# Attention sums of a windowed-attention block: high and low part of V in one stationary operand, three accumulators, gating on Pool

## The edit

- `vh` and `vl`, each padded with zero columns, become one operand `vhl`: for each kv head its 64 columns hold V's high part and the other 64 its low part. Each head then has two products (with `pth` and with `ptl`) in a bank of its own (4 and 5), and the meta keys have one in bank 3.
- The scores' eight tiles lie in banks 0 to 2 instead of 0 to 3, with a new order, and one wait (`s_side`) between two products that share bank 2; the maxima are two reductions instead of one.
- ScalarE copies the low rows of banks 4 and 5 to `osum` between the two heads' exponentials of the next chunk; VectorE adds bank 3 and then the high rows of banks 4 and 5; Pool multiplies `osum` into the gates. The factor 0.5 goes into V.
- VectorE's trailing sums move from the start of the following chunk to the end of the own chunk, ahead of the adds.
- TensorE's wait for the gating moves from ahead of the transposes to behind the first 512 tokens of the next projection block.

Declarations, initial memsets and the renaming of `vh` on ScalarE are left out of the diff, as are most lines of context.

```diff
...
@@ -148,6 +150,8 @@
         PTB, PTM = (SPARE, OB), PB[0]
+        XB, MB = (OB, SPARE), 3
@@ -218,7 +223,7 @@
         def score_tile(u, kv):
-            return ps[:, 2 * kv + u // 2, u % 2 * KEYS:u % 2 * KEYS + KEYS]
+            return ps[:, kv, u * KEYS:u * KEYS + KEYS] if u < 3 else ps[:, 2, kv * KEYS:kv * KEYS + KEYS]
@@ -397,14 +402,18 @@
                 gp.memset(ubuf[:, 0:PRE - META], 0.0).then_inc(u_halo, 1)
-                with pool.Fori(0, NCH // 2) as pair:
-                    for slot in range(2):
-                        n = NCH * h + 2 * pair + slot
-                        c = 2 * pair + slot
-                        settle(pool)
-                        pool.wait_ge(s_done, n + CREDIT)
-                        gp.tensor_copy(kw[:, META + CH * slot:META + CH * slot + CH], qk[:, c, 0, :]).then_inc(ks_in, 1)
+                def window_keys(c):
+                    pool.wait_ge(s_done, NCH * h + c + CREDIT)
+                    gp.tensor_copy(kw[:, META + CH * (c % 2):META + CH * (c % 2) + CH], qk[:, c, 0, :]).then_inc(ks_in, 1)
+                window_keys(0)
+                for c in range(NCH):
+                    if c + 1 < NCH:
+                        window_keys(c + 1)
+                    pool.wait_ge(o_sum, 2 * (NCH * h + c + 1))
+                    gslice = gates[:, 0:HT, c * CH:c * CH + CH]
+                    gp.tensor_tensor(gslice, osum[:, :].rearrange("p (j t) -> p j t", t=CH), gslice, ALU.mult).then_inc(o_gate, 1)
@@ -585,11 +594,11 @@
                 act.wait_ge(v_t, h + 1)
-                sc.activation(vtok[:, :, :].rearrange("p m f -> p (m f)"), ps[:, 0:2, :].rearrange("p b n -> p (b n)"), ACT.Copy).then_inc(v_tok, 1)
+                sc.activation(vtok[:, :, :].rearrange("p m f -> p (m f)"), ps[:, 0:2, :].rearrange("p b n -> p (b n)"), ACT.Copy, scale=0.5).then_inc(v_tok, 1)
                 if h == 0:
                     act.wait_ge(vm_t, 1)
-                    sc.activation(vmeta[0:32, :], ps[0:32, SPARE, 0:P], ACT.Copy)
-                    sc.activation(vmeta[32:64, :], ps[0:32, SPARE, 0:P], ACT.Copy).then_inc(vm_hi, 1)
+                    sc.activation(vmeta[0:32, :], ps[0:32, SPARE, 0:P], ACT.Copy, scale=0.5)
+                    sc.activation(vmeta[32:64, :], ps[0:32, SPARE, 0:P], ACT.Copy, scale=0.5).then_inc(vm_hi, 1)
@@ -604,7 +613,14 @@
                         tanh(use_a(h, 3 + 2 * j), tb)
-                def exponents(n):
+                def low_sums(n):
+                    act.wait_ge(o_done, n + 1 + CREDIT)
+                    act.wait_ge(o_gate, n + CREDIT)
+                    sc.activation(osum[0:HD, :], ps[HD:P, XB[0], :], ACT.Copy)
+                    sc.activation(osum[HD:P, :], ps[0:HD, XB[1], :], ACT.Copy).then_inc(o_low, 1)
+                def exponents(n, between=None):
@@ -616,6 +632,8 @@
                         i.then_inc(s_exp, 1)
+                        if kv == 0 and between is not None:
+                            low_sums(between)
@@ -849,7 +868,7 @@
                     dve.wait_ge(vm_hi, 1)
-                    ve.tensor_tensor(vmeta[64:96, :], ps[0:32, SPARE, 0:P], vmeta[0:32, :].bitcast(F32), ALU.subtract).then_inc(vm_done, 1)
+                    ve.scalar_tensor_tensor(vmeta[64:96, :], ps[0:32, SPARE, 0:P], 0.5, vmeta[0:32, :].bitcast(F32), ALU.mult, ALU.subtract).then_inc(vm_done, 1)
@@ -867,12 +886,14 @@
                         for kv in range(2):
-                            empty = ps[:, 2 * kv:2 * kv + 2, 0:2 * KEYS].rearrange("p b (w s) -> p b w s", w=2)[:, :, :, CH + META * kv:2 * CH + META * kv]
-                            ve.tensor_scalar(empty, empty, cst[:, 6:7], None, ALU.add).then_inc(s_mask, 1)
-                        dve.wait_ge(s_mask, 2)
-                    scores = ps[:, 0:4, 0:2 * KEYS].rearrange("p b (w s) -> p b w s", w=2)
-                    ve.tensor_reduce(mx, scores, AXX, ALU.max).then_inc(s_max, 1)
-                    dve.wait_ge(s_max, n + 1)
+                            cols = slice(CH + META * kv, 2 * CH + META * kv)
+                            for empty in (ps[:, kv, 0:3 * KEYS].rearrange("p (w s) -> p w s", s=KEYS)[:, :, cols], score_tile(3, kv)[:, cols]):
+                                ve.tensor_scalar(empty, empty, cst[:, 6:7], None, ALU.add).then_inc(s_mask, 1)
+                        dve.wait_ge(s_mask, 4)
+                    by_head = mx.rearrange("p (k u) -> p k u", u=4)
+                    ve.tensor_reduce(by_head[:, :, 0:3], ps[:, 0:2, 0:3 * KEYS].rearrange("p k (u s) -> p k u s", s=KEYS), AXX, ALU.max).then_inc(s_max, 1)
+                    ve.tensor_reduce(by_head[:, :, 3], ps[:, 2, 0:2 * KEYS].rearrange("p (k s) -> p k s", s=KEYS), AXX, ALU.max).then_inc(s_max, 1)
+                    dve.wait_ge(s_max, 2 * n + 2)
@@ -883,23 +904,6 @@
                         n = NCH * h + 4 * g + sub
-                        if sub in (1, 2):
-                            ut = PT * h + 2 * g + sub - 1
-                            dve.wait_ge(u_in, 2 * ut + 2)
-                            if h == 0:
-                                dve.wait_ge(m_ev, 2 + ut + 1)
-                            hold()
-                            ve.tensor_tensor_scan(wsum[:, :], ubuf[:, META:PRE + TOK], ubuf[:, bass.ds(META - (2 << g), META + TOK)], 0.0,
-                                                  ALU.add, ALU.subtract).then_inc(u_sum, 1)
-                            dve.wait_ge(u_sum, ut + 1)
-                            if sub == 1:
-                                dve.wait_ge(p_gate, PT * h + 2 * g)
-                            ve.scalar_tensor_tensor(pooled[:, sub - 1, :], wsum[:, META:META + TOK], cst[:, bass.ds(2 + g, 1)],
-                                                    ubuf[:, PRE:PRE + TOK], ALU.mult, ALU.subtract).then_inc(u_pool, 1)
-                            if h == 0:
-                                ve.tensor_copy(halo[:, 2 * g + sub - 1, :], ubuf[:, TOK + PRE - META:TOK + PRE]).then_inc(u_halo, 1)
@@ -925,8 +929,8 @@
                         dve.wait_ge(vw_hi, n + 1)
-                        ve.tensor_tensor(vl[lo_p:hi_p, 0:4:3, :], vtok[lo_p:hi_p, 2 * g + sub // 2, :].rearrange("p (k d) -> p k d", k=2),
-                                         vh[lo_p:hi_p, 0:4:3, :].bitcast(F32), ALU.subtract).then_inc(vw_lo, 1)
+                        ve.tensor_tensor(vhl[lo_p:hi_p, 1:3, :], vtok[lo_p:hi_p, 2 * g + sub // 2, :].rearrange("p (k d) -> p k d", k=2),
+                                         vhl[lo_p:hi_p, 0:4:3, :].bitcast(F32), ALU.subtract).then_inc(vw_lo, 1)
@@ -937,9 +941,6 @@
                         gate_tile(1)
-                        dve.wait_ge(o_done, n + 1 + CREDIT)
-                        gslice = gates[:, 0:HT, bass.ds((4 * g + sub) * CH, CH)]
-                        ve.scalar_tensor_tensor(gslice, ps[:, OB, :].rearrange("p (j t) -> p j t", t=CH), 0.5, gslice, ALU.mult, ALU.mult).then_inc(o_gate, 1)
@@ -947,6 +948,29 @@
                                                     gates[:, HT + i, :], ALU.mult, ALU.mult).then_inc(p_gate, 1)
+                        else:
+                            ut = PT * h + 2 * g + sub
+                            dve.wait_ge(u_in, 2 * ut + 2)
+                            if h == 0:
+                                dve.wait_ge(m_ev, 2 + ut + 1)
+                            hold()
+                            ve.tensor_tensor_scan(wsum[:, :], ubuf[:, META:PRE + TOK], ubuf[:, bass.ds(META - (2 << g), META + TOK)], 0.0,
+                                                  ALU.add, ALU.subtract).then_inc(u_sum, 1)
+                            dve.wait_ge(u_sum, ut + 1)
+                            if sub == 0:
+                                dve.wait_ge(p_gate, PT * h + 2 * g)
+                            ve.scalar_tensor_tensor(pooled[:, sub, :], wsum[:, META:META + TOK], cst[:, bass.ds(2 + g, 1)],
+                                                    ubuf[:, PRE:PRE + TOK], ALU.mult, ALU.subtract).then_inc(u_pool, 1)
+                            if h == 0:
+                                ve.tensor_copy(halo[:, 2 * g + sub, :], ubuf[:, TOK + PRE - META:TOK + PRE]).then_inc(u_halo, 1)
+                        dve.wait_ge(o_low, n + 1)
+                        ve.tensor_tensor(osum[:, :], ps[:, MB, :], osum[:, :], ALU.add).then_inc(o_meta, 1)
+                        dve.wait_ge(o_meta, n + 1)
+                        for kv in range(2):
+                            own = slice(HD * kv, HD * kv + HD)
+                            ve.tensor_tensor(osum[own, :], ps[own, XB[kv], :], osum[own, :], ALU.add).then_inc(o_sum, 1)
@@ -1176,12 +1200,17 @@
                     pe.wait_ge(ks_in, n + 1)
-                    for u in range(4):
-                        for kv in range(2):
+                    for a, b in ((0, 3), (1, 0), (2, 1), (3, 2)):
+                        for u, kv in ((a, 0), (b, 1)):
                             rows_kv = slice(kv * HD, kv * HD + HD)
                             window = slice(META * (1 - kv), META * (1 - kv) + KEYS)
```

(32 more changed lines are left out.)

## The computation

```python
z = rms_norm(h, norm_gain)
q, k, v, g_attn, u_pool, g_pool = split(z @ w_in)     # 1024, 128, 128, 1024, 1024, 1024 columns
q, k = rotary(q), rotary(k)                           # 16 query heads, 2 kv heads, 64 wide
# chunks of 64 tokens: keys are the 16 meta tokens, the chunk before, the own chunk
s = (q_c . k_win) / 8
m = max(max(s), sink)
p = exp(s - m) / (sum(exp(s - m)) + exp(sink - m))
o_attn = p . v_win
o_pool = trailing_means(u_pool) - u_pool, times w_pool, times pool_scale
h = h + concat(silu(g_attn) * o_attn, silu(g_pool) * o_pool) @ w_out
y = rms_norm(h, final_norm_gain)
```

## The kernel as it stood

| what | value |
|---|---|
| time, median of 3 runs | 1319.69 us (1319.02 to 1320.92) |
| profiled execution: its own time / its span | 1318.68 us / 1317.0 us |
| granted TensorE clock, mean | 0.999 |
| busy share PE / DVE / ACT / POOL | 99% / 56% / 40% / 8% |
| chain that ended last, PE's share | 97% |
| DMA | 109.90 MB, mean 83 GB/s |

### One profiled run, no edit

One profiled execution on the slowest core, in us unless ns is written; L12 is line 12 of the kernel. 1 busy time (PEld: TensorE's weight loads), 2 busy tenths in 40 slices (PEclk: granted clock), 3 DMA queues, 4 the chain that ended last, 5 costly groups with the idle time before them and its releaser, 6 DMA issues.

```text
span 1317.0 us, 17759 instructions
## 1 busy us (share of the span) xinstructions
PE 1304.1 (99%) x6437; PEld 1078.3 (82%) x6437; DVE 731.6 (56%) x1029; ACT 529.0 (40%) x1202; POOL 109.0 (8%) x130
## 2 busy tenths in 40 slices
PE   9999999999999999999999999999999999999997
PEld 9788888888888888888887888888888888888886
DVE  6644443576767674346456535356766767533634
ACT  7532222344444443225345222225444445322423
POOL 2122121100000001000001212120000000000000
PEclk9999999999999999999999999999999999999999
DMA  9511101000000005434532211110011011333452
GB/s 349 186 53 40 62 33 64 32 33 32 33 32 33 32 33 178 157 127 160 175 128 94 67 48 48 48 48 33 33 33 48 32 33 33 99 127 110 160 168 103
DMA packets 30416, 109.90 MB, mean 83 GB/s; under 512 B 3424, under 2 KB 3456, under 8 KB 30368
## 3 DMA queue, kind: packets, MB, share of 16 engines
q1 hardware_dynamic: 22032, 79.18, 17.4%
q0 software_dynamic: 8336, 30.05, 6.6%
HBM read 96.63 MB, written 12.58 MB: 83 GB/s over the span
## 4 chain that ended last, share of the span: by engine, by line
PE 97%; DMA 1%; DVE 1%; ACT 0%; issue 0%; POOL 0%; POOLq 0%
PE ps L1029 19%; PE ps L1030 19%; PE ps L1031 19%; PE ps L1270 9%; PE ps L1271 9%; PE ps L1269 9%; PE ps L1183 3%; PE ps L1216 2%; PE ps L1240 1%; PE ps L1239 1%; PE ps L1241 1%; PE ps L1224 1%; DMA xr<-in_x 1%; PE ps L1066 1%; PE ps L1040 1%; PE ps L1090 1%
## 5 line engine op out<-in xcount | busy, mean ns | idle before, releaser
L1029 PE MATMUL ps<-zh,wsplit 128*128 128x512 f32 x1072 | 423.2, 395 | 0.1
L1030 PE MATMUL ps<-zl,wsplit 128*128 128x512 f32 x1072 | 418.8, 391 | 0.0
L1031 PE MATMUL ps<-zh,wsplit 128*128 128x512 f32 x1072 | 417.7, 390 | 0.0
L711 DVE TENSOR_TENSOR wsplit<-wraw,wsplit 128x1024 fp32r<-128x1024 f32 x132 | 196.5, 1489 | 233.4 <-ACT wsplit L454 233.4
L1029 PEld LDWEIGHTS ps<-zh,wsplit 128*128 128x128 f32 x1072 | 201.2, 188 | 46.7 <-DVE wsplit L711 0.6
L1031 PEld LDWEIGHTS ps<-zh,wsplit 128*128 128x128 f32 x1072 | 201.4, 188 | 43.3
L1030 PEld LDWEIGHTS ps<-zl,wsplit 128*128 128x128 f32 x1072 | 201.4, 188 | 40.7
L454 ACT ACTIVATE wsplit<-wraw 128x1024 fp32r<-128x1024 f32 x132 | 141.0, 1068 | 225.2 <-PE ps L1271 218.7
L1270 PE MATMUL ps<-wsplit,gsh 128*128 128x512 f32 x512 | 202.7, 396 | 0.0
L1269 PE MATMUL ps<-wsplit,gsh 128*128 128x512 f32 x512 | 199.3, 389 | 0.3 <-DVE gsl L959 0.3
L1271 PE MATMUL ps<-wsplit,gsl 128*128 128x512 f32 x496 | 196.9, 397 | 0.0
(11 more groups left out here) (152 smaller groups left out, 1322.3 us busy)
## 6 DMA issues: line engine op xcount, KB each, us to landing
wraw<-in_wo SPq DMA_DIRECT2D x64, 512.0 KB, 3.2
wraw<-in_wa SPq DMA_DIRECT2D x36, 512.0 KB, 3.2
wraw<-wc SPq DMA_DIRECT2D x16, 512.0 KB, 3.3
wraw<-in_wb SPq DMA_DIRECT2D x16, 512.0 KB, 3.2
rows<-in_x POOLq DMA_DIRECT2D x16, 512.0 KB, 4.2
xr<-in_x POOLq DMA_DIRECT2D x12, 512.0 KB, 5.5
curaw<-in_wu SPq DMA_DIRECT2D x8, 512.0 KB, 7.7
wc<-cout POOLq DMA_DIRECT2D x8, 512.0 KB, 7.4
```

What stands on the lines that cost most here:

```text
L711: ve.tensor_tensor(wl[:, slot, 0:size], wraw[:, slot, 0:size], wh[:, slot, 0:size].bitcast(F32), ALU.subtract).then_inc(w_lo, 1)
L1029: te.matmul(ps[:, PB[bank], :], w_h, rhs_z(zh, tb, k), start=k == 0, stop=False)
L1030: te.matmul(ps[:, PB[bank], :], w_h, rhs_z(zl, tb, k), start=False, stop=False)
L1031: last = te.matmul(ps[:, PB[bank], :], w_l, rhs_z(zh, tb, k), start=False, stop=k == KT - 1)
```

## Expected

TensorE was taken to bound the attention stage: 1319.7 - 14.7 (matmuls removed) + 43 (stalls in chunks) + 15 (handovers) = 1363, rounded to 1364 us, range 1342 to 1386; slower given 0.92.

## Measured

The edit cost 2.8% of the run time.

The changed kernel takes 1356.22 us (median of 4 runs, 1355.48 to 1356.25) beside 1319.57 us before: 36.65 us slower, a ratio of 1.0275 with a 95% interval of 1.0257 to 1.0293. The forecast was 1364 us, within 1342 to 1386.

What follows compares the result with a forecast made beforehand.

Steps and rivals of the forecast that it cites:

- Pool's multiply: Gating after VectorE's three adds: put at the 1.86 us of Pool's 128x512 subtraction, ending at 1108.3 in the chunk counted.
- the handovers: At the two passages to the output projection, `gsl_first` waits behind the last gating: 7.5 us each, 15 us in all.
- the stalls in the chunks: TensorE waits for the gating: 1.8 us in 16 chunks, 1.0 us in 14, 43 us in all.
- no idle time to give: TensorE's matmuls follow without a gap, so its matmuls and any wait in front of one count.
- 64 matmuls fewer: Attention sums: two of seven matmuls go in each of 32 chunks, 0.23 us each, saving 14.7 us.
- the new place of its wait: TensorE waits for `o_gate` right behind the next chunk's first projection half, reached after 5 + 24 matmuls, at 1107.3.
- the scores' new order and wait: Scores in the attention stage: still eight products, and the new wait among them is priced at nothing.

## Looking back

### Why the prediction was right in time and sign, and where its steps missed

The main cause: the attention sums now reach the gates through ScalarE's two copies, three adds on VectorE of 0.69 us each and a multiply on Pool, and VectorE's next softmax stands behind those adds. That chain is longer than what TensorE has to do in the meantime, and TensorE stands 33.0 us for it in 30 chunks. With the chain left out the kernel took 1302.6 us; with the copies and Pool's multiply in place and the three adds alone left out, so that Pool does not wait for VectorE either, 1313.8 us; with everything, 1356.2 us. The adds carry 42.4 us of the difference, some 6 us of them at the two handovers, where TensorE goes from the chunks of a half to its output projection. The other 11.3 us are what the handovers cost without the adds. Against this stand the 17.0 us that the kernel gains on the one before when the chain is out of its way.

The terms added up to 1363.0 us, 1 us below the forecast of 1364. What came is 8 us less than the forecast: the stalls in the chunks were put 10 us too high, the handovers 2.5 us too low.

- That TensorE had no idle time to give, so that a new wait in front of its matmuls costs what it lasts: right. Stalls of 33.0 us and 2.5 us of slow starts behind them, and 13.0 + 4.5 us at the handovers, less the 17.0 us, are 36.0 us of the 36.65 us that were lost.
- That 64 matmuls fewer are worth 64 x 0.23 = 14.7 us: about right where TensorE sets the pace (17.0 us with the chain left out), but worth nothing in the changed kernel. With two products put back in each chunk it took 1356.4 us, the same. As an entry in the sum the 14.7 us do no harm, because the stalls were counted from TensorE's earlier arrival: what the matmuls save is waited away.
- That TensorE stands 1.8 us in half of the chunks and 1.0 us in the others, 43 us in all: right in mechanism, too large. It is 1.54 us on average and about 0.6 us, 33 us in all. The mis-sized term is Pool's multiply, put at the 1.86 us of Pool's subtraction of the same shape; it takes 1.27 us, and that subtraction takes 1.27 us too where VectorE leaves Pool alone. With 1.27 us the same sum gives stalls of 1.2 and 0.4 us, 25 us; the other 8 us are gaps of up to 0.2 us between the operations of the chain, and six chunks whose trailing sum starts 0.4 us later. That the stalls are 1.54 us where a trailing sum, moved ahead of the adds, has to end first, and 0.6 us elsewhere, was forecast in kind; whether the adds ahead of the trailing sums would save the difference, 16 x 0.94 = 15 us, no run shows. In the kernel before, the 1.86 us of the subtraction were measured beside VectorE's work:

```profile
1124.48 1.22 DVE L711 TENSOR_TENSOR wsplit<-wraw,wsplit 128x1024 fp32r<-128x1024 f32 x1
1124.98 1.86 POOL L412 TENSOR_TENSOR gsl_first<-gates_all,gsh 128x512 fp32r<-128x512 f32 x1 [27.42 <-ACT gsh L653]
1125.73 1.26 DVE L928 TENSOR_TENSOR vl<-vtok,vh 64x128 fp32r<-64x128 f32 x1
```

VectorE's subtraction (L711) is under way when Pool's starts, Pool's is long, and the next one of VectorE (L928) takes 1.26 us, as at the other handover; in the 30 other chunks it takes 0.27 to 0.29 us. The Trainium skill ("SBUF — State Buffer", section "Who interferes with whom") says that a VectorE instruction with two inputs in SBUF contends with a GpSimd instruction that reads SBUF. The trace agrees: the 128x4 add of the softmax, 0.16 us without Pool's multiply, took 1.25 us beside it.

- That TensorE stands at the new place of its wait, behind the first projection half: right, but the place is only where the loss shows. With the wait put back in front of the transposes in 23 of the 30 chunks the kernel took 1354.1 us, 2.1 us less, and those stalls now stood in front of the transposes, for the probabilities. The prediction followed one chain to TensorE and left out the second one, through VectorE's softmax, that the same adds lengthen.
- That each handover costs 7.5 us, since Pool makes the low part for the first output products behind the last gating: 6.5 us of idle time, since Pool's two operations are 1.27 us each, and then something that no term had: 8 and 13 matmuls at 0.43 us instead of 0.23 us, 4.5 us for both. 15 us were forecast, 13.0 + 4.5 = 17.5 us came. That the total is near is in part luck: one error of 2 us hides nearly half of the other. With that low part made ahead of the last gating the kernel took 1352.2 us, 4.0 us less, so the order on Pool is part of the cost.
- That the scores' new order and wait cost nothing: shown by the run with the chain left out, where they stay and TensorE has no wait in the attention stage.

### What to carry to other kernels

Work taken off the limiting engine is a gain only if what it is replaced by still fits beside that engine: add up the chain, engine by engine, from the point that releases it to the point where the limiting engine asks for its result, and do the same for everything that queues behind the new operations. Where such a chain has become the limit, moving the wait only changes its name; a run with one link left out, and one with work added to the waiting engine, show it within two kernels. Before a record is taken as a price, look at what ran on VectorE beside Pool's operation and the other way round.

### What the runs showed of the hardware that had not been expected

- TensorE's granted clock was 0.55 and 0.56 in the stretches behind the two handovers, where the engine had stood 6.5 us, with matmuls at 0.43 us, and 0.50 where it had stood 3.8 us, with the low part made ahead of the last gating; 0.50 is the lower of its two levels, 1.2 GHz. Behind the stalls of 0.5 to 1.9 us in the chunks the matmuls soon followed at 0.23 us again. The Trainium skill ("TensorE: Matmul & The Clock Gate", section "Part 1: The HAM clock gate (the "warmup" mystery)") describes a gate that puts the idle engine at half clock; the trace agrees, with 0.43 us a matmul.
- Shorter idle time did not bring a shorter slow stretch: 12 and 14 matmuls at 0.43 us behind 3.8 us, 8 and 13 behind 6.5 us, and 10 and 10 behind the same 6.5 us in the run with the wait put back in front of the transposes.
- Pool and VectorE held each other up in every chunk that has a stall. Beside Pool's multiply of 1.27 us either the 128x4 add of VectorE's softmax took 1.25 us instead of 0.16 us (7 chunks) or the 128x576 normalization 1.52 us instead of 0.76 us (23 chunks), and in 21 of the latter Pool's copy of 64 columns, which came next, took 0.77 us in place of 0.24 us.
